# Gated feed-forward stage of a decoder layer: three of four up-projection strips in two halves instead of two, first convolution tap on ScalarE, GpSimd's strip tied to the transposes, second norm ahead of its strips

## The chip, the cores and the metric

The kernel runs on 8 cores of one Trainium2 chip. Each core computes 64 of the 512 tokens by itself, and no core waits for another. The metric is the device time of the slowest core in microseconds (us).

## The reference

One decoder layer in float32: self-attention of three kinds, cross-attention into 256 memory tokens, and a gated feed-forward part with a causal depthwise convolution of width 3, each followed by a layer norm. The change lies in the last part and in the norm before it. `w_up` is 1024 x 5632, `w_down` 2816 x 1024:

```python
def conv_glu_ffn(x, w_up, conv_w, conv_b, w_down):
    u = x @ w_up
    u = lax.conv_general_dilated(u, conv_w, window_strides=(1,), padding=((CONV_WIDTH - 1, 0),),
                                 dimension_numbers=('NWC', 'WIO', 'NWC'),
                                 feature_group_count=2 * D_FF) + conv_b
    g, val = jnp.split(u, 2, axis=-1)
    return (jax.nn.gelu(g) * val) @ w_down
...
        x = layer_norm(ALPHA * x + memory_cross_attention(x, mem, w_mq[l], w_mkv[l], w_mo[l]), ln2_g[l], ln2_b[l])
        x = layer_norm(ALPHA * x + conv_glu_ffn(x, w_up[l], conv_w[l], conv_b[l], w_down[l]), ln3_g[l], ln3_b[l])
```

## The kernel before

All weights come from memory as one stream of 130 strips of 128 x 1024 floats (512 KB), in the order of the list `UNITS`. SyncE loads each strip into one of 21 slots (`ring`, `extra`, and later `prob_rows` and `forget_rows`) as soon as the strip that held the slot before has been used up.

**Split strips.** Most strips are multiplied in two halves of precision. ScalarE rounds a strip to the reduced type fp32r (`round_strip`, line 1096, tiles `w_hi`, `w_hi_more`, `w_hi_last`). VectorE (`split_low`, line 1404) or GpSimd (`split_low`, line 597) then subtracts to get the low part (`w_lo` and so on); `low_by_vector(n)` says which of the two. TensorE forms x_hi w_hi + x_hi w_lo + x_lo w_hi: six matmuls of 512 columns for a strip of `w_up` (line 1021). The halves live in 8 parts in turn, so strip n is rounded after TensorE has used split strip n-8 (`PART_FREE`). A slot is released when the low part is made.

**Raw strips** (the code calls them native) are multiplied as plain float32 (`up_native`, line 1005): two matmuls, of which each shows as two records. `NATIVE_QUARTERS = (0, 2)` makes strips 0 and 2 of every four of `w_up` raw. They need neither ScalarE nor VectorE, and hold their slot until TensorE has used them.

**The last stage** runs over 11 groups i. In group i TensorE multiplies the four strips q = 0 to 3 of 512 columns of `w_up` (256 gate, 256 value) into one PSUM bank, and behind strip 1 turns the result of group i-1 with four transposes (`turn_up`, line 1030), which wait for ScalarE's `keep_up(i-1)` (line 1332). From group 3 on two strips of `w_down` follow for group i-3 (`down`, lines 1045 to 1051), so such a group has six strips. What is left of `w_down`, strips 16 to 21, stands behind group 10. Up to strip 17 a strip is two matmuls for each 512 columns of the output, from strip 18 on (`LOW_TILES`) three. Strips 18 and 19 wait for the gated product of group 9, strips 20 and 21 for that of group 10.

**The convolution** of group i-1 is VectorE's work in group i. `convolve` makes three taps from PSUM into SBUF, `gates` for the two gate tiles and `values` for the two value tiles; each tap is two instructions of 128 x 64. Then ScalarE applies gelu (line 1339), VectorE multiplies by the values (`gate`, line 1737), ScalarE rounds the product (`gate_high`, line 1343) and VectorE makes its low part (`gate_low`, line 1742), which `down` waits for. Each engine follows a written order; ScalarE and VectorE put one strip's round or low part (`round_ahead`, `split_ahead`) in front of each of these steps. GpSimd takes one strip in four, as soon as it is rounded. Its subtraction and VectorE's are the same operation on the same shapes.

**The second norm** stands before the stage. VectorE makes the low parts of three early `w_up` strips and then the norm (`layer_norm(1, ...)`, lines 1604 to 1612) of the `mo` projection; ScalarE makes the reciprocal deviation as a diagonal (`find_rstd`, line 1229); TensorE, after 24 dummy matmul records (`warm_up`, line 687), turns and scales the rows (`turn_norm`, line 843); VectorE applies gain and bias (line 1620); ScalarE rounds (`round_norm`, line 1235) and VectorE makes the low part of the input (line 1628).

## Time and profile before

| | |
|---|---|
| median of 3 runs | 364.25 us (362.12 to 397.3) |
| profiled execution | 364.94 us |
| span of its slowest core, 5 | 362.9 us |
| TensorE matmul busy | 336.0 us, 93% of the span |
| VectorE busy | 236.0 us, 65% |
| ScalarE busy | 174.8 us, 48% |
| GpSimd busy | 118.1 us, 33% |
| DMA | 74.87 MB, mean 206 GB/s; a strip lands a median 9.0 us after its issue |

The span is one core's; the time of the execution is 2.0 us more. Busy shares are means over stages that differ much: in the last stage, from 255 us on, VectorE is busy for most of the time as well. A row of the timeline reads: start, duration, engine, line, operation, what it writes and reads, shapes, count; in brackets the idle time before it and what ended that. Matmul records overlap, so the step between two starts, not the duration, is what a matmul costs. In the chain of waits each piece is only as long as it held up the next. SBUF and PSUM are the two on-chip memories.

### The profile page before, as it was taken

Reading aid. Unit: us, or ns where it says so; the run is one execution under the profiler, and the core shown is the slowest. Engines: PE = TensorE matmul, PEld = TensorE weight load, DVE = VectorE, ACT = ScalarE, POOL = GpSimd, SP = SyncE. Lnnn points to the kernel's source line nnn. Section 1 sums busy time; section 2 is a strip of 40 time slices with the busy share of each in tenths; the row PEclk is TensorE's granted clock in tenths of the full one; section 3 lists DMA queues with packets and bytes.
Section 4 is the critical chain, followed back from the end, with each engine's and each line's share of the span. In section 5 each row is a group of like instructions: output and inputs, shape, how many; then the busy total and the mean of one; then the engine's idle time right before and its main releaser. Section 6 shows DMA issues by size and latency. Waiting matters only on the chain.

```text
span 362.9 us, 4834 instructions; the slowest of 8 cores (352.9 to 362.9 us)
## 1 busy us (share of the span) xinstructions
PE 336.0 (93%) x1725; PEld 230.8 (64%) x1725; DVE 236.0 (65%) x457; ACT 174.8 (48%) x295; POOL 118.1 (33%) x52
## 2 busy tenths in 40 slices
PE   4997999999999999978899997996999999999972
PEld 4775777666777676546569997965454545555540
DVE  1732343657685475778503348798738899999986
ACT  3643222854444354845115556671544755566630
POOL 0028805250000000569302226592021344444530
PEclk9999999999999999989699999999699999999987
DMA  6999955592000313569964871999999999990001
GB/s 197 301 247 354 312 184 184 169 319 94 0 0 2 116 60 117 187 211 317 319 242 145 298 255 41 355 289 319 238 342 304 339 352 315 330 347 24 0 0 30
DMA packets 21094, 74.87 MB, mean 206 GB/s; under 512 B 2373, under 2 KB 2501, under 8 KB 20685
## 3 DMA queue, kind: packets, MB, share of 16 engines
q1 hardware_dynamic: 20618, 71.40, 60.0%
q10 hardware_dynamic: 453, 3.17, 3.5%
q8 instruction: 13, 0.21, 0.2%
q14 instruction: 10, 0.08, 0.1%
HBM read 74.29 MB, written 0.27 MB: 205 GB/s over the span
## 4 chain that ended last, share of the span: by engine, by line
PE 76%; DVE 11%; DMA 5%; issue 3%; SPq 2%; POOL 1%; ACT 1%; DVEq 0%; ACTq 0%
PE ps L679 11%; PE ps L1005 11%; PE ps L722 11%; PE ps L1021 9%; PE ps L661 8%; DMA tab_rows<-tables 5%; PE ps L889 4%; PE ps L754 3%; PE ps L788 3%; PE ps L949 2%; PE ps L1051 2%; DVE w_lo_more L1404 2%; PE ps L900 2%; DVE w_lo L1404 2%; PE ps L1045 2%
## 5 line engine op out<-in xcount | busy, mean ns | idle before, releaser
L597 POOL TENSOR_TENSOR w_lo<-ring,w_hi 128x1024 fp32r<-128x1024 f32 x21 | 61.6, 2951 | 54.8 <-ACT w_hi L1096 54.8
L1096 ACT ACTIVATE w_hi<-ring 128x1024 fp32r<-128x1024 f32 x49 | 50.8, 1054 | 37.6 <-PE ps L661 12.8
L1404 DVE TENSOR_TENSOR w_lo<-ring,w_hi 128x1024 fp32r<-128x1024 f32 x28 | 45.8, 1652 | 6.3 <-ACT w_hi L1096 5.8
L597 POOL TENSOR_TENSOR w_lo_more<-ring,w_hi_more 128x1024 fp32r<-128x1024 f32 x6 | 14.8, 2482 | 83.9 <-ACT w_hi_more L1096 83.9
L661 PE MATMUL ps<-x_hi,w_hi 128*128 128x512 f32 x64 | 27.1, 424 | 5.8 <-DVE x_lo L1422 3.6
L1005 PE MATMUL ps<-ring,tab_rows 128*66 128x512 f32 x56 | 28.1, 626 | 0.0
L1404 DVE TENSOR_TENSOR w_lo_more<-ring,w_hi_more 128x1024 fp32r<-128x1024 f32 x10 | 18.7, 1873 | 11.9 <-ACT w_hi_more L1096 11.8
L661 PE MATMUL ps<-x_lo,w_hi 128*128 128x512 f32 x64 | 26.0, 406 | 0.0
L679 PE MATMUL ps<-w_hi,x_hi 128*128 128x512 f32 x64 | 25.9, 405 | 0.0
L661 PE MATMUL ps<-x_hi,w_lo 128*128 128x512 f32 x64 | 25.9, 405 | 0.0
L1173 ACT ACTIVATE prob_rows<-prob_rows,neg_max 66x512 f32<-66x512 f32 x20 | 14.4, 723 | 23.2 <-DVE neg_max L1526 23.2
L679 PE MATMUL ps<-w_hi,x_lo 128*128 128x512 f32 x64 | 25.0, 390 | 0.0
L679 PE MATMUL ps<-w_lo,x_hi 128*128 128x512 f32 x64 | 24.9, 390 | 0.0
L597 POOL TENSOR_TENSOR w_lo_last<-ring,w_hi_last 128x1024 fp32r<-128x1024 f32 x6 | 17.6, 2947 | 22.2 <-ACT w_hi_last L1096 22.2
L1455 DVE TENSOR_TENSOR k_lo<-ps,k_hi 128x512 fp32r<-128x512 f32 x8 | 5.5, 692 | 26.6 <-ACT k_hi L1102 26.6
L661 PEld LDWEIGHTS ps<-x_hi,w_hi 128*128 128x128 f32 x64 | 12.6, 198 | 13.2 <-DVE w_lo L1412 3.8
L1526 DVE CUSTOM_DVE_ANT_0 prob_rows<-ps,bias_rows 66x512 f32<-66x512 f32 x20 | 13.4, 683 | 11.8 <-issue 10.4
L1332 ACT ACTIVATE tab_rows<-ps,cols 66x512 f32<-66x512 f32 x11 | 7.5, 686 | 21.4 <-PE ps L1021 21.4
L597 POOL TENSOR_TENSOR w_lo<-extra,w_hi 128x1024 fp32r<-128x1024 f32 x2 | 4.7, 2369 | 39.3 <-ACT w_hi L1096 39.3
L1096 ACT ACTIVATE w_hi_more<-ring 128x1024 fp32r<-128x1024 f32 x16 | 16.5, 1050 | 1.9 <-PE ps L1021 1.9
L679 PEld LDWEIGHTS ps<-w_hi,x_hi 128*128 128x128 f32 x64 | 12.0, 188 | 5.3 <-issue 2.9
L661 PEld LDWEIGHTS ps<-x_hi,w_lo 128*128 128x128 f32 x64 | 12.6, 197 | 2.9
(250 smaller groups left out, 812.4 us busy)
## 6 DMA issues: line engine op xcount, KB each, us to landing
ring<-stream SPq DMA_DIRECT2D x97, 512.0 KB, 9.0
extra<-stream SPq DMA_DIRECT2D x18, 512.0 KB, 9.7
forget_rows<-stream SPq DMA_DIRECT2D x7, 512.0 KB, 10.5
prob_rows<-stream SPq DMA_DIRECT2D x6, 512.0 KB, 8.7
x_raw<-x_window SPq DMA_DIRECT2D x8, 256.0 KB, 7.6
ring<-stream SPq DMA_DIRECT2D x4, 256.0 KB, 7.6
mem_t<-mem_cols ACTq DMA_DIRECT2D x1, 1024.0 KB, 10.7
mem_tok<-mem_rows ACTq DMA_DIRECT2D x1, 1024.0 KB, 14.7
```

The costliest lines, as they stand in the source:

```text
L597: pool.tensor_tensor(part(False, n), slot(u), part(True, n).bitcast(F32), ALU.subtract).then_inc(part_lo_pool, 1)
L661: mm = pe.matmul(ps[:, bank, :], w[:, rows], x[:, k, :], start=(k == 0 and t == 0), stop=(k == KT - 1 and t == 2))
L679: mm = pe.matmul(ps[:, tok, :], x[:, 2 * q + k, ts], w[:, cs], start=(q == 0 and k == 0 and t == 0), stop=(q == 3 and k == 1 and t == 2))
L722: mm = pe.matmul(ps[0:NQ, banks[h], :], x[:, n, :], w[:, cs], start=(n == 0 and t == 0), stop=(n == KT - 1 and t == 2))
L754: mm = pe.matmul(ps[0:NQ, S_BANK[m], :], q[rows, kt, :], k[rows, kt, :], start=(t == 0), stop=(t == 2))
L889: mm = pe.matmul(ps[:, MEMQ_BANKS[j % 2], h * NQ:h * NQ + WIDE], slot(u)[:, c:c + P], act_flat[:, f * NQ:f * NQ + WIDE], start=(k == 0), s ...
L1005: mm = pe.matmul(ps[0:NQ, UP_BANKS[i % 2], :], x1[:, k, :], slot(u)[:, cs], start=(k == 0), stop=(k == KT - 1))
L1021: mm = pe.matmul(ps[0:NQ, UP_BANKS[i % 2], :], x[:, k, :], w[:, cs], start=(k == 0 and t == 0), stop=(k == KT - 1 and t == 2))
L1096: act.activation(part(True, n), slot(u), ACT.Copy).then_inc(part_hi, 1)
L1173: act.activation(row, row, ACT.Exp, bias=neg_max[:, m:m + 1], scale=-1.0, accum_out=den[:, m:m + 1]).then_inc(exp_done, 1)
L1404: vec.tensor_tensor(part(False, n), slot(u), part(True, n).bitcast(F32), ALU.subtract)\
L1526: vec.tensor_tensor_reduce(prob[:, m % 4, :], ps[0:NQ, S_BANK[m], :], bias[:, s % 4, :], -1.0, BIG, ALU.add, ALU.min, neg_max[:, m:m + 1]) ...
```

## The change

It has four parts.

- `NATIVE_QUARTERS = (3,)`: of four `w_up` strips only the last is raw. The stage's 66 strips now hold 55 split ones instead of 44. `keep_up` waits for the raw strip instead of the last split one.
- The first tap (weight, plus bias) is made by ScalarE in the new `first_taps`, four instructions a group, twice two. `convolve` on VectorE keeps the other two taps and waits for ScalarE's semaphore `last_taps`. Gate and value tiles are turned into two banks, so `turn_up` of groups 0 and 1 also waits until the residual has left banks 2 and 3. `gates` now stands ahead of the low part of strip 1 instead of behind it.
- GpSimd's strip of a group is now the one whose part strip 0 of `w_up` frees (`follows_turn`), and it starts only after the transposes of that group; among the first eight strips it takes the third and the sixth. In all it has 13 low parts in the stage, as before; VectorE has 42 instead of 31.
- The second norm comes ahead of all these low parts on VectorE but for the first, which lies between the norm and its gains; on ScalarE only two rounds stay ahead of `round_norm`, and six follow it.

```diff
-NATIVE_QUARTERS = (0, 2)
+NATIVE_QUARTERS = (3,)
...
+def follows_turn(n):
+
+    kind, j = UNITS[SPLIT_UNITS[n - LATE_PARTS]]
+    return n >= FIRST_UP + LATE_PARTS and kind == "up" and j % 4 == 0
...
-    return n < N_SPLIT - 2 and (n - FIRST_UP) % 4 != 1
+    if n < FIRST_UP + LATE_PARTS:
+        return n not in (FIRST_UP + 2, FIRST_UP + 5)
+    return not follows_turn(n)
...
-UP_T_BANKS = [0, 1]
+UP_T_BANKS = [[0, 1], [2, 3]]
...
                 if not low_by_vector(n):
+                    if follows_turn(n):
+                        group = UNITS[SPLIT_UNITS[n - LATE_PARTS]][1] // 4
+                        if group >= 1:
+                            pool.wait_ge(up_turned, group)
                     split_low(n)
...
-            for n in range(FIRST_UP, FIRST_UP + LATE_PARTS - 2):
-                round_strip(n)
+            round_strip(FIRST_UP)
             find_rstd(1, NQ)
+            round_strip(FIRST_UP + 1)
             round_norm(1)
-            for n in range(FIRST_UP + LATE_PARTS - 2, FIRST_UP + LATE_PARTS):
+            for n in range(FIRST_UP + 2, FIRST_UP + LATE_PARTS):
                 round_strip(n)
...
+            def first_taps(i, g):
+
+                if i >= 2:
+                    act.wait_ge(gelu_done if g == 0 else gate_made, i - 1)
+                act.wait_ge(up_turned, i + 1)
+                for j in (2 * g, 2 * g + 1):
+                    ins = act.activation(conv[:, i % 2, j, :],
+                                         ps[:, UP_T_BANKS[g][i % 2], j % 2 * NQ + HALO:(j % 2 + 1) * NQ], ACT.Identity,
+                                         bias=col(COL_CONV_B + 4 * i + j), scale=col(COL_TAP[2] + 4 * i + j))
+                ins.then_inc(last_taps, 1)
...
                 if i >= 2:
                     gate_high(i - 2)
+                if i >= 1:
+                    first_taps(i - 1, 0)
                 round_ahead("up", 4 * i + 1)
+                if i >= 1:
+                    first_taps(i - 1, 1)
...
-            split_lows(FIRST_UP, FIRST_UP + 4)
             layer_norm(1, x1_rows, MO_BANKS, (mo_half_done, 2), split_index("mo", 7))
+            split_lows(FIRST_UP, FIRST_UP + 1)
             gain_and_split(1)
-            split_lows(FIRST_UP + 4, FIRST_UP + LATE_PARTS)
+            split_lows(FIRST_UP + 1, FIRST_UP + LATE_PARTS)
...
-                made = 4 * (2 * i + g)
+                made = 2 * (2 * i + g)
+                vec.wait_ge(last_taps, 2 * i + g + 1)
                 for j in range(2):
-                    vec.tensor_scalar(dst[j], src[j][:, HALO:NQ], tap(2)(j), col(COL_CONV_B + 4 * i + 2 * g + j),
-                                      ALU.mult, ALU.add).then_inc(tap_made, 1)
-                for j in range(2):
-                    vec.wait_ge(tap_made, made + 1 + j)
                     vec.scalar_tensor_tensor(dst[j], src[j][:, 1:NQ - 1], tap(1)(j), dst[j], ALU.mult, ALU.add)\
```

On VectorE, at the second norm, before (`w_lo` and `w_lo_more` at line 1404 are low parts of the first `w_up` strips, 1604 to 1612 the norm, 1620 the gains):

```order
L1404 TENSOR_TENSOR w_lo<-ring,w_hi 128x1024
L1404 TENSOR_TENSOR w_lo_more<-ring,w_hi_more 128x1024 x2
L1604 SCALAR_TENSOR_TENSOR bias_rows<-bias_rows,ps 66x512
L1606 BN_STATS den<-bias_rows 66x6
L1604 SCALAR_TENSOR_TENSOR bias_rows<-bias_rows,ps 66x512
L1606 BN_STATS den<-bias_rows 66x6
L1608 BN_AGGR den<-den 66x2
L1612 TENSOR_SCALAR bias_rows<-bias_rows,den 66x512 x2
L1620 TENSOR_SCALAR tab_rows<-ps,cols 128x66 x4
```

and now (lines 1436, 1636 to 1644, 1652):

```order
L1711 TENSOR_TENSOR in_lo<-ps,in_hi 128x264
L1636 SCALAR_TENSOR_TENSOR bias_rows<-bias_rows,ps 66x512
L1638 BN_STATS den<-bias_rows 66x6
L1636 SCALAR_TENSOR_TENSOR bias_rows<-bias_rows,ps 66x512
L1638 BN_STATS den<-bias_rows 66x6
L1640 BN_AGGR den<-den 66x2
L1644 TENSOR_SCALAR bias_rows<-bias_rows,den 66x512 x2
L1436 TENSOR_TENSOR w_lo<-ring,w_hi 128x1024
L1652 TENSOR_SCALAR tab_rows<-ps,cols 128x66 x4
```

The three low parts of `w_up` ahead of the norm are gone; one stands between the norm and the gains.

On VectorE, a group in the middle of the stage, before (1721, 1725 and 1729 are the three taps, 1737 is `gate`, 1742 `gate_low`):

```order
L1404 TENSOR_TENSOR w_lo_more<-prob_rows,w_hi_more 128x1024
L1721 TENSOR_SCALAR bias_rows<-ps,cols 128x64 x2
L1725 SCALAR_TENSOR_TENSOR bias_rows<-ps,cols,bias_rows 128x64 x2
L1729 SCALAR_TENSOR_TENSOR bias_rows<-ps,cols,bias_rows 128x64 x2
L1721 TENSOR_SCALAR bias_rows<-ps,cols 128x64 x2
L1725 SCALAR_TENSOR_TENSOR bias_rows<-ps,cols,bias_rows 128x64 x2
L1729 SCALAR_TENSOR_TENSOR bias_rows<-ps,cols,bias_rows 128x64 x2
L1404 TENSOR_TENSOR w_lo_more<-forget_rows,w_hi_more 128x1024
L1737 TENSOR_TENSOR bias_rows<-bias_rows 128x128
L1404 TENSOR_TENSOR w_lo_last<-ring,w_hi_last 128x1024
L1742 TENSOR_TENSOR gated<-bias_rows,gated 128x2x64
L1404 TENSOR_TENSOR w_lo<-ring,w_hi 128x1024
```

and now (1754 and 1758 are the two taps left, 1766 `gate`, 1771 `gate_low`):

```order
L1754 SCALAR_TENSOR_TENSOR bias_rows<-ps,cols,bias_rows 128x64 x2
L1758 SCALAR_TENSOR_TENSOR bias_rows<-ps,cols,bias_rows 128x64 x2
L1436 TENSOR_TENSOR w_lo_last<-extra,w_hi_last 128x1024
L1436 TENSOR_TENSOR w_lo_last<-ring,w_hi_last 128x1024
L1754 SCALAR_TENSOR_TENSOR bias_rows<-ps,cols,bias_rows 128x64 x2
L1758 SCALAR_TENSOR_TENSOR bias_rows<-ps,cols,bias_rows 128x64 x2
L1766 TENSOR_TENSOR bias_rows<-bias_rows 128x128
L1436 TENSOR_TENSOR w_lo<-ring,w_hi 128x1024 x2
L1771 TENSOR_TENSOR gated<-bias_rows,gated 128x2x64
L1754 SCALAR_TENSOR_TENSOR bias_rows<-ps,cols,bias_rows 128x64 x2
L1758 SCALAR_TENSOR_TENSOR bias_rows<-ps,cols,bias_rows 128x64 x2
```

The two rows of 1721 (four instructions) have gone, there are four low parts from gate taps to the next gate taps instead of three, and the low part that stood ahead of the gate taps stands behind them.

On ScalarE, a group in the middle, before (1096 rounds, 1332 `keep_up`, 1339 gelu, 1343 `gate_high`):

```order
L1096 ACTIVATE w_hi<-ring 128x1024
L1332 ACTIVATE tab_rows<-ps,cols 66x512
L1096 ACTIVATE w_hi<-ring 128x1024
L1339 ACTIVATE bias_rows<-bias_rows 128x128
L1096 ACTIVATE w_hi<-extra 128x1024
L1096 ACTIVATE w_hi<-ring 128x1024
L1343 ACTIVATE gated<-bias_rows 128x2x64
```

and now (1111, 1347, 1365, 1369, and 1356 the new taps):

```order
L1356 ACTIVATE bias_rows<-ps,cols 128x64 x2
L1111 ACTIVATE w_hi<-ring 128x1024
L1356 ACTIVATE bias_rows<-ps,cols 128x64 x2
L1111 ACTIVATE w_hi_more<-ring 128x1024
L1347 ACTIVATE tab_rows<-ps,cols 66x512
L1365 ACTIVATE bias_rows<-bias_rows 128x128
L1111 ACTIVATE w_hi_more<-ring 128x1024
L1111 ACTIVATE w_hi_last<-forget_rows 128x1024
L1111 ACTIVATE w_hi_last<-extra 128x1024
L1369 ACTIVATE gated<-bias_rows 128x2x64
```

Two pairs of taps have come in behind `gate_high`, with one more round in the group.

## Rows read from the trace of the kernel before

**Rows 1.** The cores: span and mean granted clock of core 2.

```profile
core 2: 353.2 us, clock 0.971
```

**Rows 2.** The chain of waits on core 5: start us, us, what.

```profile
241.81 6.77 DVE w_lo_more L1404 x2
...
255.28 3.41 PE ps L1005 x4
258.69 2.16 PE ps L1021 x6
...
302.73 1.72 PE ps L1005 x4
304.45 1.40 PE ps L1021 x6
305.85 0.25 PE ps L1030 x4
...
311.05 1.72 PE ps L1005 x4
```

**Rows 3.** Timeline of core 5 at the second norm.

```profile
246.52 2.84 PE L687 MATMUL ps<-ident 128*128 128x128 f32 x24
248.50 0.67 DVE L1604 SCALAR_TENSOR_TENSOR bias_rows<-bias_rows,ps 66x512 f32<-66x512 f32 x1
252.05 0.35 ACT L1229 ACTIVATE rstd_diag<-ident,den 66x66 f32<-66x66 f32 x1
```

**Rows 4.** Timeline of core 2 at the same norm.

```profile
246.79 2.00 PE L843 MATMUL ps<-rstd_diag,bias_rows 66*128 66x66 f32 x16 [0.70 <-ACT rstd_diag L1229]
247.49 1.11 DVE L1620 TENSOR_SCALAR tab_rows<-ps,cols 128x66 f32<-128x66 f32 x4 [0.79 <-PE ps L843]
250.62 1.22 DVE L1404 TENSOR_TENSOR w_lo_last<-ring,w_hi_last 128x1024 fp32r<-128x1024 f32 x1
```

**Rows 5.** Timeline of core 5, one group in the middle, VectorE and GpSimd.

```profile
313.79 3.88 POOL L597 TENSOR_TENSOR w_lo_last<-ring,w_hi_last 128x1024 fp32r<-128x1024 f32 x1 [4.67 <-ACT w_hi_last L1096]
314.00 1.21 DVE L1404 TENSOR_TENSOR w_lo_last<-ring,w_hi_last 128x1024 fp32r<-128x1024 f32 x1
315.13 0.28 DVE L1742 TENSOR_TENSOR gated<-bias_rows,gated 128x128 fp32r<-128x128 f32 x1
315.40 3.35 DVE L1404 TENSOR_TENSOR w_lo<-ring,w_hi 128x1024 fp32r<-128x1024 f32 x1
318.67 0.58 DVE L1721 TENSOR_SCALAR bias_rows<-ps,cols 128x64 f32<-128x64 f32 x2
319.18 0.46 DVE L1725 SCALAR_TENSOR_TENSOR bias_rows<-ps,cols,bias_rows 128x64 f32<-128x64 f32 x2
319.56 0.46 DVE L1729 SCALAR_TENSOR_TENSOR bias_rows<-ps,cols,bias_rows 128x64 f32<-128x64 f32 x2
```

**Rows 6.** Timeline of core 5, a convolution beside GpSimd.

```profile
339.48 3.88 POOL L597 TENSOR_TENSOR w_lo<-ring,w_hi 128x1024 fp32r<-128x1024 f32 x1 [4.68 <-ACT w_hi L1096]
341.92 0.45 DVE L1729 SCALAR_TENSOR_TENSOR bias_rows<-ps,cols,bias_rows 128x64 f32<-128x64 f32 x2
```

**Rows 7.** Timeline of core 5 at the end of the last group.

```profile
343.31 4.78 POOL L597 TENSOR_TENSOR w_lo_more<-ring,w_hi_more 128x1024 fp32r<-128x1024 f32 x2
344.21 0.41 PE L1030 MATMUL ps<-ident,tab_rows 66*128 66x66 f32 x4
348.38 0.65 PE L1049 MATMUL ps<-w_hi,gated 128*64 128x512 f32 x2 [1.85 <-DVE gated L1742]
355.27 0.40 PE L1051 MATMUL ps<-w_lo_more,gated 128*64 128x512 f32 x1
```

**Rows 8.** Core 5, one stretch: busy us of PE, PEld, DVE, ACT, POOL; clock, DMA share, GB/s.

```profile
334.00:344.00 10.00, 10.00 (x41) 5.41 (x40) 9.64 (x29) 6.56 (x9) 5.32 (x3) 1.00 0.00 0
```

**Rows 9.** Timeline of core 5, ScalarE: two strips rounded back to back.

```profile
303.18 2.00 ACT L1096 ACTIVATE w_hi<-ring 128x1024 fp32r<-128x1024 f32 x2
```

**Rows 10.** One line of ScalarE: duration ns min, median, max, first and last start.

```profile
L1265 ACT ACTIVATE mem_q_flat<-ps x16: 281/281/283, 191.8 to 212.2; 128x132 f32<-128x132 f32 x16
```

More of the change, by code:

```diff
@@ L485, in build_layer @@
         up_turned = sem("up_turned")
+        last_taps = sem("last_taps")
         tap_made = sem("tap_made")
@@ L1028, in turn_up @@
                     pe.wait_ge(value_conv, i - 1)
-                for g in range(4):
-                    mm = pe.transpose(ps[:, UP_T_BANKS[i % 2], g * NQ:(g + 1) * NQ], up_out[:, i % 2, g * P:(g + 1) * P],
+                if i < 2:
+                    pe.wait_ge(res_evac, i + 1)
+                for j in range(4):
+                    mm = pe.transpose(ps[:, UP_T_BANKS[j // 2][i % 2], j % 2 * NQ:(j % 2 + 1) * NQ], up_out[:, i % 2, j * P:(j + 1) * P],
                                       ident[0:NQ, 0:NQ])
@@ L1327, in keep_up @@
             def keep_up(i):
-                act.wait_ge(split_used, SPLIT_OF[UNIT_AT["up", 4 * i + 3]] + 1)
+                act.wait_ge(direct_used, direct_through("up", 4 * i + 3))
                 if i >= 2:
@@ L1372, in _ @@
             gate_high(GROUPS - 2)
+            first_taps(GROUPS - 1, 0)
+            first_taps(GROUPS - 1, 1)
             gelus(GROUPS - 1)
@@ L1717, in convolve @@
                 dst = [conv[:, i % 2, 2 * g + j, :] for j in range(2)]
-                src = [ps[:, UP_T_BANKS[i % 2], (2 * g + j) * NQ:(2 * g + j + 1) * NQ] for j in range(2)]
-                made = 4 * (2 * i + g)
+                src = [ps[:, UP_T_BANKS[g][i % 2], j * NQ:(j + 1) * NQ] for j in range(2)]
+                made = 2 * (2 * i + g)
+                vec.wait_ge(last_taps, 2 * i + g + 1)
                 for j in range(2):
-                    vec.tensor_scalar(dst[j], src[j][:, HALO:NQ], tap(2)(j), col(COL_CONV_B + 4 * i + 2 * g + j),
-                                      ALU.mult, ALU.add).then_inc(tap_made, 1)
-                for j in range(2):
-                    vec.wait_ge(tap_made, made + 1 + j)
                     vec.scalar_tensor_tensor(dst[j], src[j][:, 1:NQ - 1], tap(1)(j), dst[j], ALU.mult, ALU.add)\
@@ L1727, in convolve @@
                 for j in range(2):
-                    vec.wait_ge(tap_made, made + 3 + j)
+                    vec.wait_ge(tap_made, made + 1 + j)
                     ins = vec.scalar_tensor_tensor(dst[j], src[j][:, 0:OWN], tap(0)(j), dst[j], ALU.mult, ALU.add)
@@ L1753, in gates @@
             def gates(i):
-                vec.wait_ge(up_turned, i + 1)
-                if i >= 2:
-                    vec.wait_ge(gelu_done, i - 1)
                 convolve(i, 0, gate_conv)
             def values(i):
-                if i >= 2:
-                    vec.wait_ge(gate_made, i - 1)
                 convolve(i, 1, value_conv)
@@ L1767, in _ @@
                     gate_low(i - 2)
-                split_ahead("up", 4 * i + 1)
                 if i >= 1:
                     gates(i - 1)
+                split_ahead("up", 4 * i + 1)
                 split_ahead("up", 4 * i + 2)
```

## The prediction

> **What bounds the kernel now.** I read the spans of the cores first: core 5 ends last, at 362.9 us, and core 2 at 353.2 with nearly the same mean clock [rows 1], so something other than the clock costs core 5 time. Then the chain of waits of core 5. In the middle of the last stage it is TensorE alone: a raw strip takes 1.72, a split one 1.40, the transposes 0.25, and a group of six strips comes round every 311.05 - 302.73 = 8.32 [rows 2]. So the two strips of `w_down` take 8.32 - 2 x 1.72 - 2 x 1.40 - 0.25 = 1.83 together. Only at both ends does the chain leave TensorE. At the second norm it runs through two low parts of 6.77 on VectorE [rows 2], behind which the norm starts at 248.50, though the dummy matmuls ran from 246.52 on [rows 3]; and the first raw strip behind the wait takes 3.41 and the first split one 2.16, about twice and one and a half times what they take later [rows 2]: half clock. At the end TensorE waits 1.85 for a low part while GpSimd makes its last two (4.78 from 343.31), and ends at 355.67, 11.46 behind the last transposes [rows 7].
>
> **The other resource** is VectorE with GpSimd. Both read SBUF for a low part, and the timeline shows them taking turns: VectorE's low part takes 1.21 alone and 3.35 beside GpSimd's, GpSimd's 3.88 [rows 5]. 3.35 - 1.21 = 2.14, so one of GpSimd's costs VectorE up to about 2.3. The taps of the convolution read PSUM, and those are not held up: a pair takes 0.45 amid GpSimd's subtraction, 0.46 without it [rows 5, 6].
>
> **The change, part by part.** Times are of core 5; the sum is made against its profiled execution, 364.94, which lies 0.7 above the median of the runs, 364.25.
>
> The norm. The second half of `mo`'s last two strips, six matmuls or 1.40, stands between the first half's sum and the dummy matmuls at 246.52, so that sum is there at about 245.2, and VectorE is free by then. From the norm's first instruction (248.50) to the start of the diagonal (252.05) it is 3.55 [rows 3]; from 245.3 that gives 248.9, and with 0.35 for the diagonal 249.3, which is when the dummy matmuls end (246.52 + 2.84). The turning takes 2.00 on core 2, where only 0.70 of idle time stands before it [rows 4], and so TensorE can begin the stage at 251.4 instead of 255.28. But strip 1's low part now stands behind the gains: these start at 250.4 (the first low part, 1.2, stands before them), take 250.62 - 247.49 = 3.13 as on core 2 [rows 4], and then 1.13 for the low part: 254.65. TensorE has used strip 0 by 252.8 and waits 1.85. Strip 2 is GpSimd's: ScalarE rounds it after the norm, to 254.2, GpSimd gets at it at 254.65 and is done at 257.0. Strips 1, 2 and the raw one then end between 260.1 at full clock and 261.7 at half clock for the first two; before, the fourth strip ended at 258.69 + 2.16 + 1.72 + 1.40 = 263.97 [rows 2]. In the fast case ScalarE is late instead: six rounds in steps of 0.95 (2.00 for two [rows 9]), the table load, three more rounds and the residual bring the first new transposes to 264.4, 0.5 after TensorE wants them. So this part gives 2.2 to 3.4. A wait of 1.85 was followed by half clock at the end of the stage before (from 348.38 to 355.67 the last four strips take 7.29, and at full clock 4 x 1.5 x 0.915 = 5.5 [rows 7]), so I take **2.2**.
>
> One raw strip less. Groups 1 to 10 save 1.72 - 1.40 each, **3.2** in all, to a period of 8.00; group 0's is in the part above. What hides the eleven more rounds on ScalarE (1.05 each) is its idle time; if it had none, `keep_up` would come late and TensorE with it. The new taps have no row. The nearest are a copy of 128 x 132 out of PSUM, 0.28 [rows 10], and a small one with a scale from a column, 0.35 [rows 3]; four of them and five rounds, `keep_up`, gelu and `gate_high` make about 7 of 8.00. Either price fits, so the tap costs nothing itself. Its new wait on the transposes has the rounds of strips 1 and 2 behind it, which are wanted a group and a half later; GpSimd's new wait has only its own later low parts behind it.
>
> VectorE. It gives up the first taps, 0.51 a pair, two pairs a group, and takes one more low part, 1.13. A group now costs it four low parts (4.52), two halves of the convolution at 4 x 0.19 = 0.77, and `gate` and `gate_low` at about 0.2 each (a step of 0.27 in [rows 5] with its wait): 6.46. GpSimd's 2.3 comes on top, less what falls on a convolution, 0.77. That is 8.0, exactly TensorE's new period. So VectorE cannot make up what it is behind. And it starts behind: from 253.5 to the low part that TensorE waits for at the end it has 41 low parts (46.5), 20 halves of the convolution (15.4) and 20 gate steps (4.0), GpSimd has 13 low parts (29.9), of which ten lie over a convolution (-7.7). That ends at 341.6, and with some 1.0 of waiting for ScalarE at 342.6.
>
> The end. TensorE is 2.2 + 3.2 = 5.4 earlier: last transposes at 338.8. It wants the gated product of group 9 after them and strips 16 and 17, 0.25 + 1.83, at 340.9. It waits 1.7. Four strips of 1.37 then take 5.5 and, with the same loss of clock as before, 7.3: TensorE ends at 349.9 instead of 355.67, **5.8** earlier. Taking away GpSimd's last two parts thus brings only 0.4 here, because VectorE's own lag takes their place. The norm and the output behind it are unchanged.
>
> The stream. It was done before 334, with nothing moved from there to 344 [rows 8], while TensorE used the last strips after 352. The first low parts come some 8 later and give back their slots later; the last strip then lands about when it is wanted by ScalarE, at 334 or later. I cost it at nothing; without that cover a late strip costs what it is late.
>
> **Sum:** 364.94 - 5.8 = 359.1, and from the median 364.25 - 5.8 = **358.5**, 1.6% less.
>
> **The rivals.** First, VectorE keeps up. For it: the lag of 1.7 is a difference of large sums, and a wait below that need not lose clock (core 2's 0.70 did not [rows 4]). Then strips 16 to 21 take 0.25 + 1.83 + 5.5 = 7.6 behind the transposes instead of 11.46, a gain of 3.8 there, and 2.2 + 3.2 + 3.8 = 9.2 in all: 355.1; with the better start 353.9.
>
> Second, GpSimd's part does not fall on the convolution. In the trace GpSimd asked at 313.79, VectorE still ran a low part at 314.00 and `gate_low` at 315.13, and GpSimd was served only then (it ended at 317.67) [rows 5]; by that, one that waits slips to the next convolution, which the forecast uses. The Trainium skill ("SBUF — State Buffer", section "Who interferes with whom") says that whichever issues first gets the shared pair of ports for the whole instruction. By that rule GpSimd would be next at the boundary after 313.79, which this trace contradicts. As a mechanism of this kernel it reads: GpSimd, released by the transposes while VectorE is still in the low parts of `w_down`, goes between two of them, and that group costs VectorE 6.46 + 2.3 = 8.77. Half of the ten so add 3.8 to VectorE's sum: 346.4, TensorE ends 5.5 + 1.9 later at 353.8, 1.9 earlier than before: 362.4. The lag would show earlier too, since ScalarE's `gate_high` waits for `gate` and stands before `keep_up`, which the next transposes wait for. Against it: as the lag grows, the transposes meet VectorE in the value half of the convolution, which covers GpSimd again.
>
> Third, slower: the same mechanism in all ten groups, 7.7, puts the product of group 9 at 350.3 and TensorE's end at 357.7, 2.0 later than before: 366.3. It decides from 348.3 on (355.67 less 7.4), that is when seven or eight of the ten miss the convolution. A late stream on top would be needed to reach 2% slower.
>
> **How the numbers follow.** Forecast 0.43 (gain 4.5 to 7.5), VectorE keeps up 0.27, half uncovered 0.20, all uncovered 0.08, anything else 0.02. 2% is 7.3 us, about what a measurement of this kernel tells from no change. Over it on the fast side lie the first rival and the edge of the forecast, 0.33; over 2% slower 0.04; the rest is within. The range 354.0 to 363.5 leaves out the third rival and the slow edge of the second.
>
> **What would show it.** Right: in the changed profile the first strip of the stage starts near 251.4 and TensorE then waits near 2 for strip 1; a period of 8.00 in groups 3 to 10; tap pairs of 0.46 beside GpSimd; GpSimd's part near 2.4 where it starts in a convolution; a wait of 1 to 2.5 before strip 18. Wrong: TensorE waiting in the middle for `keep_up` or a low part, a period well above 8.0 on VectorE, ScalarE's taps above 0.35, or a stream that ends after 334.

## The result and the profile after

| | median | runs | ratio to before |
|---|---|---|---|
| before | 363.19 us | 361.92 to 364.25, and one of 397.3 | |
| changed | 366.79 us | 366.56 to 366.91 | 1.011, 95% interval 1.0065 to 1.0156 |

In a few executions (the one of 397.3 here) a die ran at a lower granted clock; these count in the medians and not in the ratios.

The changed kernel is slower by 3.6 us, or 1.1% by the ratio. The prediction was 358.5 with a range of 354.0 to 363.5, so it has the sign wrong and the time lies outside the range. It lies where the third rival put it (366.3).

The profiled execution of the changed kernel has a span of 364.8 us, on core 3:

```profile
core 3: 364.8 us, clock 0.962
```

The start of the last stage on core 3 (timeline; start us, us, what, idle before it and what ended it), which answers to [rows 2 to 4]:

```profile
249.34 0.45 PE L1034 MATMUL ps<-w_hi,in_hi 128*66 128x512 f32 x1
...
252.84 0.42 PE L1034 MATMUL ps<-w_hi,in_hi 128*66 128x512 f32 x1 [1.89 <-DVE w_lo L1436]
...
255.10 0.41 PE L1034 MATMUL ps<-w_hi_more,in_hi 128*66 128x512 f32 x1 [0.70 <-POOL w_lo_more L606]
```

TensorE no longer waits for the norm's diagonal. It starts strip 0 at 249.34, then waits 1.89 for strip 1's low part and 0.70 for strip 2's, as the prediction had it. What comes next it did not have (timeline of core 3: VectorE, then ScalarE, then TensorE):

```profile
255.96 3.39 DVE L1436 TENSOR_TENSOR w_lo_last<-ring,w_hi_last 128x1024 fp32r<-128x1024 f32 x1
...
260.40 4.54 DVE L1436 TENSOR_TENSOR w_lo<-ring,w_hi 128x1024 fp32r<-128x1024 f32 x2
...
272.19 1.52 DVE L1766 TENSOR_TENSOR bias_rows<-bias_rows 128x128 f32<-128x128 f32 x1
...
273.74 0.31 ACT L1369 ACTIVATE gated<-bias_rows 128x128 fp32r<-128x128 f32 x1 [3.40 <-DVE bias_rows L1766]
...
277.01 0.68 ACT L1347 ACTIVATE tab_rows<-ps,cols 66x512 f32<-66x512 f32 x1
...
277.74 0.46 PE L1045 MATMUL ps<-ident,tab_rows 66*128 66x66 f32 x4 [2.94 <-ACT tab_rows L1347]
...
280.00 2.96 PE L1018 MATMUL ps<-forget_rows,tab_rows 128*66 128x512 f32 x4
...
287.42 0.41 PE L1045 MATMUL ps<-ident,tab_rows 66*128 66x66 f32 x4
```

VectorE is at its low parts until far into the next group: one beside GpSimd's takes 3.39 instead of 1.21, a pair 4.54. The first `gate` thus comes only at 272.19, and itself takes 1.52 beside GpSimd. ScalarE has stood at `gate_high` for it (3.40 idle), and in ScalarE's program order `keep_up` is behind `gate_high`: the rows of the next turn are copied at 277.01 and TensorE has waited 2.94 for them. The raw strip behind that wait takes 2.96 instead of 1.88, and the granted clock is 0.50 from 278.8 to 282.2: the clock was lost as well. The next turn comes at 287.42, 9.68 later, where later groups take 8.0.

The middle of the stage on core 3, which answers to [rows 5, 6] (timeline; TensorE's transposes at 303.40 and 311.38 give a period of 7.98):

```profile
303.40 0.41 PE L1045 MATMUL ps<-ident,tab_rows 66*128 66x66 f32 x4
...
311.38 0.41 PE L1045 MATMUL ps<-ident,tab_rows 66*128 66x66 f32 x4
...
313.63 0.29 DVE L1766 TENSOR_TENSOR bias_rows<-bias_rows 128x128 f32<-128x128 f32 x1
313.82 3.52 POOL L606 TENSOR_TENSOR w_lo_last<-extra,w_hi_last 128x1024 fp32r<-128x1024 f32 x1 [5.38 <-ACT w_hi_last L1111]
313.84 1.22 DVE L1436 TENSOR_TENSOR w_lo_more<-ring,w_hi_more 128x1024 fp32r<-128x1024 f32 x1
314.97 3.45 DVE L1436 TENSOR_TENSOR w_lo_last<-forget_rows,w_hi_last 128x1024 fp32r<-128x1024 f32 x1
...
318.54 0.47 DVE L1754 SCALAR_TENSOR_TENSOR bias_rows<-ps,cols,bias_rows 128x64 f32<-128x64 f32 x2
...
319.42 0.31 ACT L1365 ACTIVATE bias_rows<-bias_rows 128x128 f32<-128x128 f32 x1 [1.52 <-DVE bias_rows L1758]
319.64 1.99 ACT L1111 ACTIVATE w_hi<-ring 128x1024 fp32r<-128x1024 f32 x2
...
321.54 1.04 ACT L1111 ACTIVATE w_hi_more<-ring 128x1024 fp32r<-128x1024 f32 x1
322.71 2.41 POOL L606 TENSOR_TENSOR w_lo_more<-ring,w_hi_more 128x1024 fp32r<-128x1024 f32 x1 [5.37 <-ACT w_hi_more L1111]
322.73 4.60 DVE L1436 TENSOR_TENSOR w_lo<-ring,w_hi 128x1024 fp32r<-128x1024 f32 x2
...
327.46 0.46 DVE L1754 SCALAR_TENSOR_TENSOR bias_rows<-ps,cols,bias_rows 128x64 f32<-128x64 f32 x2
```

Three things are to be seen here. From one first pair of taps (318.54) to the same pair of the next group (327.46) VectorE takes 8.92; over the six groups from 291.9 to 345.2 it is 8.88 a group, against TensorE's 8.0. Second, GpSimd's part lies beside a low part of VectorE: 3.45 for one that takes 1.21 alone, and 4.60 for a pair (4.60 - 1.13 = 3.47 for the first). 3.45 - 1.21 = 2.24 is what VectorE loses, of the 2.41 that GpSimd's part takes. Third, the wait for the transposes, which the change gives GpSimd, decides nothing: GpSimd starts when ScalarE has rounded its strip (322.71, behind the round at 321.54), and ScalarE stands in line with VectorE: gelu waits for the first half of the convolution (1.52 idle at 319.42), three rounds follow, and 3.3 us after gelu's start, when GpSimd is let go, VectorE has just come to the two low parts that its program has between `gate` and `gate_low`. This closed loop holds GpSimd to the same place in all six groups: its record starts within 0.02 us of the first of these low parts each time.

The whole stretch in the middle (us, busy us of PE, PEld, DVE, ACT, POOL with instructions, clock, DMA share, GB/s):

```profile
300.00:332.00 32.00, 31.84 (x137) 17.93 (x136) 31.64 (x56) 24.88 (x43) 9.79 (x4) 1.00 0.87 281
```

VectorE is busy for 31.64 of 32 us, GpSimd for 9.79, and ScalarE has 7 us free. TensorE still looks full here, since it has parts in store; it uses these up by 334. The first taps on ScalarE (page, group of L1356):

```profile
L1356 ACT ACTIVATE bias_rows<-ps,cols 128x64 f32<-128x64 f32 x44 | 15.1, 398 | 0.0
```

The end of the last groups on core 3, which answers to [rows 7] (timeline):

```profile
340.54 3.45 POOL L606 TENSOR_TENSOR w_lo_last<-ring,w_hi_last 128x1024 fp32r<-128x1024 f32 x1 [6.51 <-ACT w_hi_last L1111]
...
335.16 0.44 PE L1034 MATMUL ps<-w_hi_last,in_hi 128*66 128x512 f32 x1 [0.71 <-DVE w_lo_last L1436]
...
344.68 0.46 PE L1045 MATMUL ps<-ident,tab_rows 66*128 66x66 f32 x4 [2.73 <-ACT tab_rows L1347]
...
350.28 0.95 PE L1064 MATMUL ps<-w_hi_more,gated 128*64 128x512 f32 x2 [2.76 <-DVE gated L1771]
...
357.16 0.39 PE L1066 MATMUL ps<-w_lo,gated 128*64 128x512 f32 x1
```

Here the lag is paid: TensorE waits 2.73 at the last turn and 2.76 for the last gated product, with 0.71 for a low part a group earlier. It ends at 357.55.

### The profile page after: what moved, and what is told of

It reads as the page before. It is cut to its first block and busy times, and to the rows that moved or that the text cites. A ratio compares the mean times of both kernels' runs of the same rounds, so it can differ in the third digit from the quotient of the medians.

```text
span 364.8 us, 4933 instructions; the slowest of 8 cores (361.8 to 364.8 us)
## 1 busy us (share of the span) xinstructions
PE 332.2 (91%) x1747; PEld 232.3 (64%) x1747; DVE 242.4 (66%) x424; ACT 196.1 (54%) x350; POOL 115.9 (32%) x52
## 5 line engine op out<-in xcount | busy, mean ns | idle before, releaser
L1111 ACT ACTIVATE w_hi<-ring 128x1024 fp32r<-128x1024 f32 x59 | 61.3, 1054 | 34.9 <-PE ps L674 14.7
L606 POOL TENSOR_TENSOR w_lo<-ring,w_hi 128x1024 fp32r<-128x1024 f32 x21 | 57.4, 2745 | 56.1 <-ACT w_hi L1111 52.8
L1436 DVE TENSOR_TENSOR w_lo<-ring,w_hi 128x1024 fp32r<-128x1024 f32 x38 | 60.6, 1617 | 5.5 <-ACT w_hi L1111 5.4
L1436 DVE TENSOR_TENSOR w_lo_more<-ring,w_hi_more 128x1024 fp32r<-128x1024 f32 x10 | 16.7, 1668 | 6.3 <-ACT w_hi_more L1111 6.2
L674 PEld LDWEIGHTS ps<-x_hi,w_hi 128*128 128x128 f32 x64 | 12.6, 197 | 11.2 <-issue 4.0
L606 POOL TENSOR_TENSOR w_lo_last<-ring,w_hi_last 128x1024 fp32r<-128x1024 f32 x5 | 14.9, 2981 | 12.7 <-ACT w_hi_last L1111 12.7
L1034 PE MATMUL ps<-w_hi,in_hi 128*66 128x512 f32 x34 | 14.5, 425 | 2.0 <-DVE w_lo L1436 2.0
L1356 ACT ACTIVATE bias_rows<-ps,cols 128x64 f32<-128x64 f32 x44 | 15.1, 398 | 0.0
L674 PEld LDWEIGHTS ps<-x_hi,w_lo 128*128 128x128 f32 x64 | 12.6, 197 | 2.9
L606 POOL TENSOR_TENSOR w_lo<-extra,w_hi 128x1024 fp32r<-128x1024 f32 x2 | 5.8, 2922 | 26.4 <-ACT w_hi L1111 26.4
```

The costliest lines, as they stand in the source:

```text
L606: pool.tensor_tensor(part(False, n), slot(u), part(True, n).bitcast(F32), ALU.subtract).then_inc(part_lo_pool, 1)
L674: mm = pe.matmul(ps[:, bank, :], w[:, rows], x[:, k, :], start=(k == 0 and t == 0), stop=(k == KT - 1 and t == 2))
L1034: mm = pe.matmul(ps[0:NQ, UP_BANKS[i % 2], :], x[:, k, :], w[:, cs], start=(k == 0 and t == 0), stop=(k == KT - 1 and t == 2))
L1111: act.activation(part(True, n), slot(u), ACT.Copy).then_inc(part_hi, 1)
L1356: ins = act.activation(conv[:, i % 2, j, :], ps[:, UP_T_BANKS[g][i % 2], j % 2 * NQ + HALO:(j % 2 + 1) * NQ], ACT.Identity, bias=col(COL_C ...
L1436: vec.tensor_tensor(part(False, n), slot(u), part(True, n).bitcast(F32), ALU.subtract)\
```

## Experiments

Theory: VectorE and GpSimd together are the bound in the middle, since GpSimd's part falls on VectorE's low parts and not on the convolution. The rivals: ScalarE with its new taps is the bound; the eleven further low parts alone are too much wherever GpSimd's lie; the norm ahead of the strips is the cause. "Step" below is VectorE's time from one group's first pair of taps to the next group's, in the middle of the stage on core 3 or 5.

| kernel | edit | median us | ratio to before, 95% | step |
|---|---|---|---|---|
| before | | 362.2 to 363.2 | | 8.54 |
| changed | | 366.79 | 1.011 (1.0065 to 1.0156) | 8.88 |
| e1 | changed, norm behind | 364.99 | 1.007 (1.0038 to 1.0102) | 8.90 |
| e2 | changed, GpSimd released by first tap | 364.18 | 1.0031 (1.0005 to 1.0057) | 8.53 |
| e3 | changed, taps back on VectorE | 371.72 | 1.0235 (1.0194 to 1.0276) | 9.62 |
| e4 | before, taps on ScalarE | 360.63 | 0.9934 (0.989 to 0.9979) | 8.32 |
| e5 | before, norm ahead | 357.59 | 0.9878 (0.9853 to 0.9902) | 8.54 |
| e6 | before, one raw strip in four | 370.02 | 1.022 (1.0189 to 1.0251) | 8.7 to 11.0, mean 10.1 |
| e7 | e2 and convolution in one piece | 353.48 | 0.9761 (0.9741 to 0.9781) | 7.6 to 8.0 |
| e8 | e7, norm behind | 355.19 | 0.9818 (0.9791 to 0.9846) | 8.0 |
| e9 | changed, GpSimd's parts on VectorE | 354.24 | 0.9779 (0.9747 to 0.9811) | 7.8 to 8.0 |
| e10 | changed, convolution in one piece | 356.1 | 0.9811 (0.9789 to 0.9833) | 6.5 and 9.3 by turns |
| e11 | before, norm ahead and taps | 360.52 | 0.9922 (0.9893 to 0.9951) | 8.3 |
| e12 | e9 and convolution in one piece | 353.68 | 0.9747 (0.9728 to 0.9766) | 7.7 to 8.3 |

### The norm, GpSimd's start and the taps, one at a time

**e1_norm_behind.** In the program of each engine the norm is moved back, e.g. on VectorE:

```diff
-            layer_norm(1, ...)
-            split_lows(FIRST_UP, FIRST_UP + 1)
-            gain_and_split(1)
-            split_lows(FIRST_UP + 1, FIRST_UP + LATE_PARTS)
+            split_lows(FIRST_UP, FIRST_UP + 4)
+            layer_norm(1, ...)
+            gain_and_split(1)
+            split_lows(FIRST_UP + 4, FIRST_UP + LATE_PARTS)
```

> The changed kernel with the second norm back behind the first up strips on VectorE, GpSimd and ScalarE, as the kernel before has it; everything else as changed. My theory (VectorE and GpSimd between them are the bound in the middle, 8.88 us a group against TensorE's 8.00, and the norm ahead only adds a backlog of low parts at the start of the stage): the stage starts some 3 us later (about 254.5 instead of 251.4), the 2.94 us wait ahead of the second turn and its three slow microseconds go, VectorE's step from gate to gate stays at 8.8 to 8.9, so 364 to 367 us, against 366.8 for the changed kernel. The rival that the norm ahead of the strips is the whole cause: 363.2 (before) less 3 for the raw strip, 360 us.

Measured 364.99, step 8.90. The 2.94 wait ahead of the second turn is gone, the one for the diagonal (3.1 on core 3) is back, and the end waits as in the changed kernel: 3.2 at the last turn. So the norm ahead is not the cause of the loss. The medians differ by 1.8 us in favour of the norm behind, but the two intervals overlap from 1.0065 to 1.0102, so that the norm ahead costs anything here is not shown.

**e2_pool_in_conv.**

```diff
-                            pool.wait_ge(up_turned, group)
+                            pool.wait_ge(tap_made, 4 * (group - 1) + 1)
```

> The changed kernel, but GpSimd's low part of a group waits for VectorE's first tap of the convolution instead of for the turn, so that it cannot start ahead of it. My theory (GpSimd's 3.5 to 3.9 us lie on VectorE's low parts and only add to them): if it now overlaps the taps, which read PSUM, VectorE's step from gate to gate falls from 8.88 to 8.0 to 8.3, and the time to 359 to 363 us. If instead ScalarE's round of GpSimd's strip is what starts GpSimd (it ended 5 us after the turn in the middle groups), the added wait is long satisfied and nothing changes: 366 to 367 us. The rival that the low parts on VectorE alone fill it: nothing changes either, and the step stays at 8.88 with GpSimd's part beside the taps.

Measured 364.18, and the step fell to 8.53 only. A group on core 5 (timeline, VectorE and GpSimd):

```profile
313.16 0.47 DVE L1754 SCALAR_TENSOR_TENSOR bias_rows<-ps,cols,bias_rows 128x64 f32<-128x64 f32 x2
313.51 2.42 POOL L606 TENSOR_TENSOR w_lo_last<-extra,w_hi_last 128x1024 fp32r<-128x1024 f32 x1 [6.12 <-DVE bias_rows L1754]
...
313.93 4.22 DVE L1436 TENSOR_TENSOR w_lo<-ring,w_hi 128x1024 fp32r<-128x1024 f32 x2
...
321.69 0.47 DVE L1754 SCALAR_TENSOR_TENSOR bias_rows<-ps,cols,bias_rows 128x64 f32<-128x64 f32 x2
```

The wait now decides (GpSimd starts at 313.51, 0.35 behind the first tap), but only two taps are left of this half of the convolution, so 3.09 - 1.21 = 1.88 us of the part still fall on the low part behind (the pair's 4.22 less a step of 1.13 is 3.09). The step confirms the sum. Without GpSimd's part a group of the changed kernel takes VectorE 8.88 less some 2.23, that is 6.65 (the expectations below use 6.62), and 6.65 + 1.88 = 8.53. The direction was right, and the size was off because half a convolution is too short a cover: 0.77, of which 0.35 pass before GpSimd is in. It also separates the rival "low parts alone": the same low parts on VectorE with less overlap of GpSimd's are quicker.

**e3_taps_back.** ScalarE's `first_taps` are left out, and VectorE makes the four taps of a group in `convolve` again:

```diff
+                for j in range(2):
+                    vec.tensor_scalar(dst[j], src[j][:, HALO:NQ], tap(2)(j), col(COL_CONV_B + 4 * i + 2 * g + j),
+                                      ALU.mult, ALU.add).then_inc(tap_made, 1)
```

> The changed kernel with the first tap of each convolution back on VectorE (44 instructions of 398 ns leave ScalarE, 40 and 4 of about 0.3 us come to VectorE). My theory (VectorE is the bound, ScalarE only follows): the step from gate to gate rises from 8.88 to about 9.8 to 10.1, over nine groups some 8 to 10 us more, 374 to 378 us. The rival that ScalarE's taps of 0.40 us make ScalarE the bound: the step falls to 8.3 or less and the time to 360 to 363 us.

Measured 371.72, 5 us slower than the changed kernel, step 9.62. ScalarE was therefore not the bound. The timeline of core 3:

```profile
309.15 0.59 DVE L1750 TENSOR_SCALAR bias_rows<-ps,cols 128x64 f32<-128x64 f32 x2
...
314.14 2.23 DVE L1766 TENSOR_TENSOR bias_rows<-bias_rows 128x128 f32<-128x128 f32 x1
...
318.77 0.58 DVE L1750 TENSOR_SCALAR bias_rows<-ps,cols 128x64 f32<-128x64 f32 x2
```

Two pairs at 0.51 add 1.02 to the step; of GpSimd's part, which now meets the `gate` (2.23 instead of 0.29), 1.94 is left on VectorE: 6.65 + 1.02 + 1.94 = 9.61. I had expected 374 to 378, since I did not count on the smaller loss beside `gate`.

**e4_taps_only.** The kernel before with the changed kernel's `first_taps`, its banks and `convolve`.

> The kernel before with one edit: the first taps on ScalarE. My theory: VectorE's step falls from 8.55 us to 7.3 to 7.6, below TensorE's own 8.32, so that the middle runs at TensorE's pace and a small part is gained, 360.5 to 362.5 us against 363.2 before. The rival that ScalarE becomes the bound with 1.6 us more a group: slower than before, 365 to 370 us.

Measured 360.63, step 8.32, which is TensorE's: VectorE has air. It is what the theory gives, and no sign of ScalarE as a bound with 44 taps of 0.40.

### The other two parts alone, and room for VectorE

**e5_norm_only.** The reverse of e1's edit, on the kernel before.

> The kernel before with one edit: the second norm ahead of the first up strips on VectorE, GpSimd and ScalarE. My theory: TensorE starts the stage some 3 us earlier, but VectorE then has the same low parts still to make and its step (8.55 us) is longer than TensorE's 8.32, so most of the 3 us is given back as waits later: 361.5 to 364 us, against 362.6 before. The rival that the norm ahead is simply worth its wait: 360 us or less. The rival that it is the cause of the loss: 366 us or more.

Measured 357.59, 4.6 us faster. My own expectation missed; the time is the one that the rival "simply worth its wait" gave (360 or less), though the gain is more than the wait of 3.1. Waits of TensorE on core 3 from 245 to 352 (us in total, times, longest):

```profile
PE ps L1049 <- DVE gated L1742: 2.5, 2, 1.8
PE ps L1030 <- ACT tab_rows L1332: 1.3, 1, 1.3
```

The kernel before waits 3.1 and 1.8 on the same core. VectorE's step is 8.54 here, 0.2 a group above TensorE's, and I had this lag eat the 3 us. It did not: the waits for `gated` at the end are 2.5 instead of 1.8, and the second turn waits 1.3, so 2.0 of the waits come back. And the kernel before ran at half clock from 250.1 to 256.9, behind its wait of 3.1, and from 345.6 to 349.1; this one, on core 3, nowhere between 224 and its last microseconds (cores 2 and 4 lose 3.4 us near 341). The norm ahead of the strips is thus worth more than its wait, as long as VectorE's lag stays small.

**e6_raw_only.**

```diff
-NATIVE_QUARTERS = (0, 2)
+NATIVE_QUARTERS = (3,)
-                act.wait_ge(split_used, SPLIT_OF[UNIT_AT["up", 4 * i + 3]] + 1)
+                act.wait_ge(direct_used, direct_through("up", 4 * i + 3))
```

> The kernel before with one edit: one up strip in four raw instead of two (and ScalarE's copy of the up rows waiting on the last direct strip accordingly); GpSimd still makes one low part in four. My theory (VectorE and GpSimd take turns, and their sum is the bound): 11 more low parts, three quarters of them on VectorE at 1.13 us and one quarter on GpSimd at 2.4, bring the step from 8.55 to 9.5 to 10.2, over some eight groups 8 to 13 us, 370 to 376 us. The rival that TensorE is the bound and gains 0.32 us a group: 359 to 361 us.

Measured 370.02, step 9.8: this is the part of the change that costs. It takes 0.32 a group off TensorE, and puts 1.5 on VectorE's step; TensorE waits 5.4 for the rows of a turn and 2.9 for low parts on core 3.

**e7_conv_whole.** e2's edit, and on VectorE (on ScalarE the same with its `first_taps`):

```diff
                 if i >= 1:
                     gates(i - 1)
+                    values(i - 1)
                 split_ahead("up", 4 * i + 1)
                 split_ahead("up", 4 * i + 2)
-                if i >= 1:
-                    values(i - 1)
                 split_ahead("up", 4 * i + 3)
```

> The changed kernel with GpSimd's low part released by VectorE's first tap, and both halves of the convolution put one behind the other on VectorE (eight taps, 1.54 us), ScalarE's four first taps likewise. My theory: GpSimd's 2.41 us now lie beside some 1.2 us of taps, VectorE's step is 6.62 + 2.41 - 1.2 = 7.8 us, below TensorE's 8.00, which becomes the bound: 358.5 to 361 us. The rival that it is ScalarE, in program order (its round of the half after the gate, then the copy of the up rows), which holds the step: it stays at 8.5 and the time at 364 us or more.

Measured 353.48, 2.4% faster than the kernel before and 13.3 us faster than the changed one. Timeline of core 3:

```profile
301.06 0.46 DVE L1753 SCALAR_TENSOR_TENSOR bias_rows<-ps,cols,bias_rows 128x64 f32<-128x64 f32 x2
301.41 2.38 POOL L606 TENSOR_TENSOR w_lo<-extra,w_hi 128x1024 fp32r<-128x1024 f32 x1 [5.17 <-DVE bias_rows L1753]
...
302.60 2.27 DVE L1435 TENSOR_TENSOR w_lo<-ring,w_hi 128x1024 fp32r<-128x1024 f32 x1
...
308.61 0.46 DVE L1753 SCALAR_TENSOR_TENSOR bias_rows<-ps,cols,bias_rows 128x64 f32<-128x64 f32 x2
```

GpSimd starts at 301.41, and the eight taps go on beside it at their own pace until 302.6. The low part behind takes 2.27, so 1.06 of GpSimd's 2.4 us reach VectorE, and the step is 308.61 - 301.06 = 7.55. (The sum of 6.65 and 1.06 would be 7.71; a pause of 0.16 between the value half and the `gate` is gone.) Later it settles at TensorE's 8.0. TensorE is without a gap in the middle:

```profile
300.00:332.00 32.00, 32.00 (x138) 18.29 (x137) 31.43 (x58) 28.95 (x49) 9.52 (x4) 1.00 0.87 288
```

From 245 to the end on core 3 it waits 1.88 and 0.70 for the first two low parts, and nowhere else above 0.4; nor is the clock lost again before the last microseconds. I had expected 358.5 to 361, since I counted the step and not the waits and the half clock at the end.

**e8_whole_norm_behind.** e7 with e1's edit.

> As e7_conv_whole, and the second norm back behind the first up strips. If the norm ahead is worth its 3 us once VectorE has room, this is 2 to 3 us slower than e7_conv_whole: 361 to 363.5 us. If the norm ahead only adds a backlog, as e1_norm_behind against the changed kernel suggests, it is 1 to 2 us faster: 357.5 to 359.5 us.

Measured 355.19: the norm ahead is worth 1.7 us here, less than the 2 to 3 of the first expectation but of its sign (both expected times are too high, as they were built on e7's). The same edit is worth 4.6 in the kernel before, 1.7 once VectorE has room, and nothing that can be told in the changed kernel.

### Is GpSimd's part worth anything?

**e9_low_on_vector.**

```diff
-    return not follows_turn(n)
+    return True
```

> The changed kernel, but GpSimd makes no low part of the late strips: VectorE makes all five of a group. My theory (in the changed kernel GpSimd's 2.41 us lie almost whole on VectorE, whose own low part costs 1.13): VectorE's step falls from 8.88 to 6.62 + 1.13 = 7.75 us, under TensorE's 8.00, and the time to 353 to 357 us, near e7_conv_whole. The rival that GpSimd's part runs beside VectorE for a good part and spares it work: the step rises to 9 or more and the time to 368 us or more.

Measured 354.24, 12.6 us faster than the changed kernel by giving VectorE more work. Timeline of core 3:

```profile
301.04 0.47 DVE L1754 SCALAR_TENSOR_TENSOR bias_rows<-ps,cols,bias_rows 128x64 f32<-128x64 f32 x2
...
306.60 1.22 DVE L1436 TENSOR_TENSOR w_lo_last<-forget_rows,w_hi_last 128x1024 fp32r<-128x1024 f32 x1
307.73 1.22 DVE L1436 TENSOR_TENSOR w_lo_last<-extra,w_hi_last 128x1024 fp32r<-128x1024 f32 x1
...
309.07 0.47 DVE L1754 SCALAR_TENSOR_TENSOR bias_rows<-ps,cols,bias_rows 128x64 f32<-128x64 f32 x2
```

Each low part takes 1.22, none is stretched, and the step is 8.03, TensorE's (on core 5, where VectorE has no gap between its low parts, it is 7.80). VectorE pays 1.13 for a part of its own and had paid 2.24 for GpSimd's. This and e7 are two ways to the same end, and both refute the rival "the low parts alone are too many": this kernel has one more a group on VectorE than the changed one.

**e10_conv_order_only.** Only the second edit of e7; GpSimd waits for the transposes.

> The changed kernel with the two halves of the convolution one behind the other, on ScalarE and VectorE as in e7_conv_whole, and GpSimd's wait left as changed (for the turn). My theory: GpSimd still starts when ScalarE's round of its strip ends, beside VectorE's low parts, so the step stays at 8.7 to 8.9 and the time at 364 to 367 us. The rival that the order alone made e7_conv_whole fast: 353 to 355 us.

Measured 356.1. I had expected no effect of the order alone, and was wrong. Timeline of core 3, VectorE and GpSimd:

```profile
299.35 2.35 DVE L1435 TENSOR_TENSOR w_lo<-ring,w_hi 128x1024 fp32r<-128x1024 f32 x2
299.52 4.64 POOL L606 TENSOR_TENSOR w_lo<-extra,w_hi 128x1024 fp32r<-128x1024 f32 x1 [5.38 <-ACT w_hi L1111]
...
301.82 0.47 DVE L1753 SCALAR_TENSOR_TENSOR bias_rows<-ps,cols,bias_rows 128x64 f32<-128x64 f32 x2
...
303.36 1.89 DVE L1435 TENSOR_TENSOR w_lo<-ring,w_hi 128x1024 fp32r<-128x1024 f32 x1
...
307.24 2.71 POOL L606 TENSOR_TENSOR w_lo_last<-extra,w_hi_last 128x1024 fp32r<-128x1024 f32 x1 [3.08 <-PE ps L1045]
307.64 3.40 DVE L1435 TENSOR_TENSOR w_lo_last<-forget_rows,w_hi_last 128x1024 fp32r<-128x1024 f32 x1
310.96 0.28 DVE L1770 TENSOR_TENSOR gated<-bias_rows,gated 128x128 fp32r<-128x128 f32 x1
```

Groups of two kinds take turns. In one GpSimd asks at 299.52 and stands until about 301.76 (its record ends at 304.16, and it needs 2.4): it then lies beside the eight taps, and only 1.89 - 1.21 = 0.68 falls on a low part. In the next it asks at 307.24 and falls on a low part of 3.40, 2.19 lost. From 301.82 to 311.17 are 9.35, and the group before took 6.47; 7.9 on average, just below TensorE's 8.0. So it is the theory's own price (what lies on a low part is lost, what lies on taps is not) that holds, and my forecast of where GpSimd falls that was wrong a second time.

The Trainium skill ("SBUF — State Buffer", section "Who interferes with whom") calls the shared pair of ports an exclusive lock and says that issue order decides who blocks. The lock is what every stretched row here shows: VectorE loses 2.24 of GpSimd's 2.41. The order, read from the starts of the records, is not so simple: GpSimd asked at 299.52, ahead of VectorE's second low part of the pair that began at 299.35, and still came behind it; in the changed kernel it asked at 313.82, 0.02 ahead of a low part, and came behind that one (3.52 us, timeline of GpSimd: first 1.1 of waiting), but at 322.71, again 0.02 ahead of one, it came first.

**e11_norm_and_taps.** The kernel before with the edits of e4 and e5.

> The kernel before with two edits, the norm ahead of the strips and the first taps on ScalarE, and its two raw strips in four. TensorE's step stays 8.32 us, VectorE has room. If a raw strip less is worth the 0.32 us a group that TensorE's instructions show, this is some 3 us behind e7_conv_whole: 355.5 to 357.5 us. If it is worth nothing, 353 to 354 us.

Measured 360.52, outside both expectations and slower than e5 alone (their intervals overlap only from 0.9893 to 0.9902). The timeline of TensorE on core 3:

```profile
262.15 0.43 PE L1033 MATMUL ps<-ident,tab_rows 66*128 66x66 f32 x4 [2.80 <-ACT mem_t L1385]
```

The taps on ScalarE come with a second pair of banks for the transposes (`UP_T_BANKS`), banks 2 and 3, in which the residual rows stand. The first two turns so wait for ScalarE's copies of these (`mem_t`, L1385), and with the norm ahead that is a wait of 2.80 where e5 has 1.27; cores 5 and 7, the two longest, have a stretch of half clock at it (263.8 to 267.2 on core 5), the other six none. In the changed kernel the same wait is 0.3. The edits are thus not additive, and this run says nothing of the price of a raw strip. No run isolates this bank, so this reading is the trace's only.

**e12_vector_whole.** e9 with e7's order.

> As e9_low_on_vector, with the two halves of the convolution one behind the other. VectorE's step has no overlap to lose or gain from the order: the same as e9_low_on_vector within 1 us. If the order of the taps is worth something of itself (an earlier gate, and so an earlier round of it on ScalarE), 1 us or more faster.

Measured 353.68, 0.6 below e9 and level with e7; the order is worth nothing that can be told when GpSimd has no part. e7 and e12 beat both kernels by more than 2%.

## Why the prediction was wrong, step by step

**The step that failed** is the term "less what falls on a convolution, 0.77" in VectorE's sum, 6.46 + 2.3 - 0.77 = 8.0. Measured: 6.65 + 2.24 - 0 = 8.89, against a step of 8.88 (6.65 is what is left of the step without GpSimd's part; e9's 7.80 on core 5 less 1.13 is 6.67). The other two terms were good within 0.2. The forecast took from [rows 5] that a GpSimd that waits slips to the next convolution. In the kernel before it did so in one group, that of [rows 6]; in [rows 5], as in the groups around it, its part fell on the low part of 3.35 that follows `gate_low`. And it asked beside `gate` there as well (timeline of core 5):

```profile
313.80 0.27 DVE L1737 TENSOR_TENSOR bias_rows<-bias_rows 128x128 f32<-128x128 f32 x1
```

In the kernel before one low part lies between `gate` and `gate_low`, in the changed one two, and GpSimd's part falls on one of these. When GpSimd asks is set by ScalarE's round of its strip, not by the wait that the diff adds. The trace had it: in [rows 5] GpSimd's idle time of 4.67 ended with ScalarE's `w_hi_last`. e2, e7 and e10, which move this overlap, and e9, which takes it away, give steps of 8.53, 7.55, 7.9 and 7.8 and times between 353.48 and 364.18, all below the changed kernel's.

**Its consequence for the end.** The lag was put at 1.7 us for TensorE; it waited 0.71 + 2.73 + 2.76 = 6.20. The third rival had this mechanism, with a step of 8.77 and 366.3 us. It put the product of group 9 at 350.3 and TensorE's end at 357.7; core 3 has 350.28 and 357.55. That closeness is in part luck: it counted on a start at 251.4 and no early wait, and the start was 2 us earlier and the early waits took more than that back. I gave it 0.08 and should have given it much more: a saturated sum of 8.0 against 8.0 had no room for an error.

**The early lag** was named only with the second rival (ScalarE's `gate_high` waits for `gate` and stands before `keep_up`), and not priced: 2.94 on TensorE, and 1.7 for the half clock behind it (9.68 to the next turn instead of 8.0). From the first strip of the stage to TensorE's end the prediction had 349.9 - 251.4 = 98.5 and the trace has 357.55 - 249.34 = 108.2. Of the 9.7 between them 2.94 + 1.7 + (6.20 - 1.7) = 9.1 are these, and 0.4 are two small waits in the last groups.

**The norm** was right in its course (no wait for the diagonal, then 1.89 and 0.70 for low parts where 1.85 and a small one were expected). Its price of 2.2 was a matter of what surrounds it: 4.6 in the kernel before (e5), 1.7 with room on VectorE (e8), none that can be told in the changed kernel (e1).

**One raw strip less**: TensorE's period of 8.00 was right. That it is worth 3.2 was wrong for this kernel: alone it costs 7.9 us (e6), because the low parts go to the pair of engines that is the bound. In e7 to e9 it can be had, since VectorE keeps up with TensorE's 8.0.

**The taps on ScalarE**: 0.398 each in the mean of 44, a step of 0.29 within a pair, outside the 0.28 to 0.35 that I bounded it by. "Costs nothing itself" held (e3, e4, e7): e7's ScalarE is busier still, 28.95 of 32 us, and TensorE has no gap. The pair of taps beside GpSimd kept its 0.46, as forecast.

**The stream** cost nothing, as forecast; DMA moved 281 GB/s from 300 to 332, all but done by 330, and TensorE has no wait for it.

## What to carry to other kernels

Here a low part given to GpSimd was paid by VectorE almost in full (2.24 for one that it would do itself in 1.13) unless it lay beside the taps, which read PSUM; so either keep such work on VectorE (e9) or put it under one long unbroken stretch of such instructions, released by the first of them (e7). Where an engine's start is to be timed, find what ended its idle time in the trace: a new wait changes nothing if another one ends later. When a sum comes out exactly at the bound, the forecast is a coin toss on the smallest term, and each rival on that term needs a large chance.
